# Streamed weights in half pieces, with six places in the opening and four later, and one more head's query weights kept

**Profile.** How to read it: one execution, slowest core, us unless ns; L and a number is a source line. 1 busy time by engine, 2 the same in 40 slices (tenths; PEclk the granted TensorE clock), 3 DMA queues, 4 the chain that set the end, 5 groups by cost and what they waited for, 6 DMA issues and landing times.

```text
span 1561.3 us, 12663 instructions
## 1 busy us (share of the span) xinstructions
PE 1290.6 (83%) x3716; PEld 636.4 (41%) x3716; DVE 1114.9 (71%) x2468; ACT 587.3 (38%) x1605; POOL 594.9 (38%) x529
## 2 busy tenths in 40 slices
PE   8997999989879898889767898888756877877776
PEld 3454555444435444445333454444422323322222
DVE  0226779767888776888898776788888866767654
ACT  0321333364356455543243243333333433333322
POOL 0001334444344433444344443454445443443331
PEclk9998999999999999999889999999998999999999
DMA  8456999999999999999999999999999999999995
GB/s 274 172 164 240 386 400 380 378 414 417 412 411 416 416 415 421 413 398 418 408 376 415 415 415 416 420 417 410 422 422 421 406 415 421 422 422 421 421 422 233
DMA packets 118757, 604.38 MB, mean 387 GB/s; under 512 B 13713, under 2 KB 37281, under 8 KB 53025
## 3 DMA queue, kind: packets, MB, share of 16 engines
q0 software_dynamic: 73728, 536.90, 83.5%
q1 hardware_dynamic: 44960, 66.68, 12.2%
HBM read 601.45 MB, written 2.10 MB: 387 GB/s over the span
## 4 chain that ended last, share of the span: by engine, by line
DMA 42%; PE 36%; DVE 10%; issue 5%; ACT 5%; POOL 1%; SPq 0%; DVEq 0%; POOLq 0%; ACTq 0%
DMA ring<-in_experts_dram,idx 36%; PE bank L907 15%; DMA linear_sb<-in_experts_dram,idx 5%; PE bank L875 4%; PE bank L652 4%; DVE ring L1425 3%; PE bank L681 3%; PE bank L649 2%; PE bank L683 2%; DVE acc L1441 2%; DMA wst<-in_w_query_dram 2%; POOL ring L627 1%; ACT small L1167 1%; ACT diag L1173 1%; PE bank L843 1%
## 5 line engine op out<-in xcount | busy, mean ns | idle before, releaser
L907 PE MATMUL bank<-ring,diag 128*128 128x512 f32 x1472 | 717.7, 627 | 200.1 <-ACT diag L1173 197.1
L627 POOL DMA_INDIRECT ring<-in_experts_dram,idx x460 | 529.3, 1151 | 853.8 <-PE bank L907 502.3
L907 PEld LDWEIGHTS bank<-ring,diag 128*128 128x128 f32 x1472 | 277.4, 198 | 578.2 <-ACT diag L1173 295.4
L1425 DVE CUSTOM_DVE_ANT_0 ring<-ring,linear_sb 128x1024 f32<-128x1024 f32 x227 | 275.2, 1222 | 142.9 <-DMA ring<-in_experts_dram,idx 141.9
L1425 DVE CUSTOM_DVE_ANT_0 ring<-ring,x_first 128x1024 f32<-128x1024 f32 x233 | 280.8, 1221 | 103.3 <-DMA ring<-in_experts_dram,idx 102.4
L1163 ACT ACTIVATE small<-small 128x2 f32<-128x2 f32 x255 | 51.8, 203 | 630.1 <-DVE small L1425 629.7
L1173 ACT ACTIVATE diag<-ident,small 128x128 f32<-128x128 f32 x410 | 147.7, 396 | 8.3
L1167 ACT ACTIVATE small<-small 128x1 f32<-128x1 f32 x510 | 122.4, 287 | 8.4
L1441 DVE SCALAR_TENSOR_TENSOR acc<-ring,small,acc 128x1024 f32<-128x1024 f32 x92 | 117.6, 1279 | 6.5 <-DVE small L1415 4.9
L907 PE MATMUL bank<-linear_sb,diag 128*128 128x512 f32 x176 | 88.2, 626 | 21.3 <-ACT diag L1173 21.3
L964 ACT ACT_TABLE_LOAD x52 | 66.7, 1283 | 86.8 <-DVE small L1387 32.5
(11 more groups left out here) (198 smaller groups left out, 1211.2 us busy)
## 6 DMA issues: line engine op xcount, KB each, us to landing
wst<-in_w_query_dram SPq DMA_DIRECT2D x21, 1024.0 KB, 25.9
wst<-in_w_out_dram SPq DMA_DIRECT2D x12, 1024.0 KB, 12.0
ring<-in_w_in_dram SPq DMA_DIRECT2D x4, 2048.0 KB, 10.5
wst<-in_w_in_dram SPq DMA_DIRECT2D x8, 1024.0 KB, 14.0
ring<-in_experts_dram,idx POOLq DMA_INDIRECT x460, 14.7
ring<-in_xT_dram SPq DMA_DIRECT2D x4, 512.0 KB, 7.2
wst<-in_w_in_dram SPq DMA_DIRECT2D x4, 512.0 KB, 8.0
wst<-in_w_in_dram SPq DMA_DIRECT2D x1, 2048.0 KB, 9.1
```

The source lines that it names most:

```text
L627: g.indirect_dma_start(rows[s], None, experts, bass.IndirectOffsetOnAxis(ap=idx[:, col:col + 1], axis=0)).then_inc(landed[s], 16)
L907: mm = t.matmul(bank[n][:], diag[:, s, :], rows[s][:, D + n * 512:D + (n + 1) * 512], start=VALS[m] == (VALS[b * SLOTS - 1] if b else 0) + ...
L1425: ins = v.tensor_tensor_reduce(u, u, x_sb[b], 1.0, 0.0, ALU.mult, ALU.add, dots[:, t:t + 1])
```

**Timings so far.**

| | before |
|---|---|
| median of three runs | 1562.65 us (1559.49 to 1563.29) |
| the profiled execution | 1563.33 us, of which the span is 1561.3 us |
| PE busy | 1290.6 us (83%) |
| DVE busy | 1114.9 us (71%) |
| ACT, POOL busy | 587.3 and 594.9 us (38% each) |
| mean granted clock of TensorE | 0.961 |
| data moved by DMA | 604.38 MB, of it 536.90 MB on the gathers' queue and 66.68 MB on the hardware queue |
| the chain that ended last, by engine | DMA 42%, PE 36%, DVE 10%, issue 5%, ACT 5% |
| loads of w_query into wst | 21 of 1024 KB |

**Reference program.**

```python
def hybrid_mixer(x, w_in, w_gla_gate, b_gla_gate, gla_norm_g, sb_norm_g, w_out):
    proj = x @ w_in                                   # (512, 3088)
    q_g, k_g, v_g, g_g, a_lr, q_s, k_s, v_s = jnp.split(proj, SPLIT_POINTS, axis=-1)
    log_a = log_sigmoid(a_lr @ w_gla_gate + b_gla_gate) / GLA_GATE_TEMP
    o_gla = rms_norm(gla_mixer(q_g, k_g, v_g, log_a), gla_norm_g) * silu(g_g)   # 4 heads, chunks of 64
    o_sb = rms_norm(stick_breaking(q_s, k_s, v_s), sb_norm_g)                   # 8 heads, causal
    return jnp.concatenate([o_gla, o_sb], axis=-1) @ w_out                      # (1024, 1024)

def peer_ffn(x, w_query, sub_keys, expert_u, expert_v):
    qry = (xt @ w_query).reshape(T, 8, 2, 128)        # w_query (1024, 2048): 256 columns a head
    scores = einsum('thpc,hpnc->thpn', qry, sub_keys) # 2 x 128 keys a head
    # top 16 of each half, top 16 of the 256 sums: 16 experts a head, 128 a token
    h = gelu(einsum('tkd,td->tk', expert_u[idx], x))
    return einsum('tk,tkd->td', gate * h, expert_v[idx])

x = layer_norm(ALPHA * x + hybrid_mixer(x, ...), ln1_g, ln1_b)
x = layer_norm(ALPHA * x + peer_ffn(x, ...), ln2_g, ln2_b)
```

**Patch.** A piece is now loaded as two halves of 512 KB, each with a place of its own. A place is refilled when the half before in it has been read. There are six places up to the start of the second pass; then the loads take turns in four of them, and the other two (2 x 1024 floats a partition) take the sixth head's w_query columns, loaded once, after the last halves that lay there. The query step makes the first four of the eight contraction steps for its blocks and then the last four. 

```diff
--- before.py
+++ after.py
@@ -31,9 +31,9 @@
 GROUP = 2
 TICKS = SLOTS // GROUP
 LAST = NB * TICKS - 1
-PIECE = 2048
-WST = 3
-KEPT = 7
+PIECE = 1024
+WST, HALVES = 6, 4
+KEPT = (7, 5)
 ZB = 3
 SP_BUFS = W_BUFS = 4
 PARTS = 4
@@ -337,9 +337,24 @@
 for _step, _arg in PLAN:
     _seen[_step] = _seen.get(_step, 0) + 1
     ORD[_step, _arg] = _seen[_step]
-PIECES = [_s for _s in PLAN if not (_s[0] == "query" and _s[1][1] == KEPT) and
+PIECES = [_s for _s in PLAN if not (_s[0] == "query" and _s[1][1] in KEPT) and
           (_s[0] in ("mix", "query") or (_s[0] == "p2" and _s[1][1] % 4 == 0))]
 PIECE_AT = {_s: _i for _i, _s in enumerate(PIECES)}
+PLAIN = [_s for _s in PIECES if _s[0] != "p2"]
+
+
+HALF_AT, HALF_PREV, HALF_USE, LAST_IN = [], [], [], {}
+_queue = [(s, None) for s in (4, 5, 0, 1, 2, 3)]
+for _n in range(2 * len(PIECES)):
+    _s, _m = _queue.pop(0)
+    while _s >= HALVES and PIECES[_n // 2][0] == "p2":
+        LAST_IN[_s] = _m
+        _s, _m = _queue.pop(0)
+    HALF_AT.append(_s)
+    HALF_PREV.append(_m)
+    HALF_USE.append(1 if _m is None else HALF_USE[_m] + 1)
+    _queue.append((_s, _n))
+HALF_NEXT = {_m: _n for _n, _m in enumerate(HALF_PREV) if _m is not None}
 
 
 def hybrid_layer(nc, x, xT, w_in, w_gate, b_gate, gains, w_out, ln, w_query, keysT, experts, out):
@@ -400,7 +415,7 @@
         wa = wst[:, 4096:4096 + KC * RANK].rearrange("p (k n) -> p k n", k=KC)
         wg = wst[0:RANK, 4096 + KC * RANK:4096 + KC * RANK + 2 * P]
         rows = [ring[:, i * 2 * D:(i + 1) * 2 * D] for i in range(RING)] + [linear_sb[:, 6144:8192]]
-        piece = [wst[:, i * PIECE:(i + 1) * PIECE] for i in (2, 0, 1)]
+        piece = [wst[:, i * PIECE:(i + 1) * PIECE] for i in range(WST)]
 
         qsT = stick_sb[:, 0:2048].rearrange("p (h t) -> p h t", h=4)
         ksT = stick_sb[:, 2048:4096].rearrange("p (h t) -> p h t", h=4)
@@ -423,7 +438,9 @@
 
         osT_of = [osT[:], osT[:], osT[:], ogT[:, 0]]
         x_sb = [x_first[:], linear_sb[:, 0:1024], x_first[:], linear_sb[:, 5120:6144]]
-        kept = linear_sb[:, 1024:3072].rearrange("p (k n) -> p k n", k=KC)
+
+        kept = [linear_sb[:, 1024:3072].rearrange("p (k n) -> p k n", k=KC),
+                wst[:, HALVES * PIECE:WST * PIECE].rearrange("p (k n) -> p k n", k=KC)]
         sp = [sp_sb[:, i * 512:(i + 1) * 512] for i in range(SP_BUFS)]
         wT_late = [linear_sb[:, 3072 + i * 512:3584 + i * 512] for i in range(W_BUFS)]
 
@@ -464,7 +481,9 @@
             sem(n) for n in ("wa_in", "ln1_in", "ln2_in", "keys_in", "gT_in", "bg_in"))
         x_in = [sem(f"x_in{i}") for i in range(3)]
         piece_in = [sem(f"piece_in{i}") for i in range(WST)]
-        ln2_spread, kept_in = sem("ln2_spread"), sem("kept_in")
+        ln2_spread = sem("ln2_spread")
+        kept_in = [sem(f"kept_in{i}") for i in range(len(KEPT))]
+        half_used = sem("half_used")
         act_steps, dve_steps, pool_steps, made = (sem(n) for n in ("act_steps", "dve_steps", "pool_steps", "made"))
         proj_done, ev_done = sem("proj_done"), sem("ev_done")
         heads_turned, heads_copied, rest_in, p2_done, p2_copied = (
@@ -500,18 +519,28 @@
             def load_w(g):
                 sp_eng.dma_start(w_buf[g], w_v[:, :, COLS[g]:COLS[g] + 512]).then_inc(w_in_sem[g], 16)
 
-            def load_piece(i):
-                step, (b, j) = PIECES[i]
+            def load_half(n):
+                step, (b, j) = PIECES[n // 2]
+                s, half = HALF_AT[n], n % 2
                 if step == "mix":
-                    src = wo_v[:, 2 * j:2 * j + 2, :]
-                    dst = piece[i % WST].rearrange("p (k n) -> p k n", k=2)
+                    src, dst = wo_v[:, 2 * j + half, :], piece[s]
                 elif step == "p2":
-                    src = w_v[:, j:j + 4, COLS[b]:COLS[b] + 512]
-                    dst = piece[i % WST].rearrange("p (k n) -> p k n", k=4)
+                    src = w_v[:, j + 2 * half:j + 2 * half + 2, COLS[b]:COLS[b] + 512]
+                    dst = piece[s].rearrange("p (k n) -> p k n", k=2)
                 else:
-                    src = wq_v[:, :, j * QW:(j + 1) * QW]
-                    dst = piece[i % WST].rearrange("p (k n) -> p k n", k=KC)
-                sp_eng.dma_start(dst, src).then_inc(piece_in[i % WST], 16)
+                    src = wq_v[:, 4 * half:4 * half + 4, j * QW:(j + 1) * QW]
+                    dst = piece[s].rearrange("p (k n) -> p k n", k=4)
+                sp_eng.dma_start(dst, src).then_inc(piece_in[s], 16)
+
+            def load_next(n, used, count):
+
+                if n in HALF_NEXT:
+                    sp_eng.wait_ge(used, count)
+                    load_half(HALF_NEXT[n])
+                elif n == max(LAST_IN.values()):
+                    sp_eng.wait_ge(used, count)
+                    h = KEPT[-1]
+                    sp_eng.dma_start(kept[-1], wq_v[:, :, h * QW:(h + 1) * QW]).then_inc(kept_in[-1], 16)
 
             def load_ln(dst, first, done):
                 for i in range(2):
@@ -534,12 +563,13 @@
             sp_eng.dma_start(keys[:], keysT).then_inc(keys_in, 16)
             sp_eng.dma_start(x_sb[0], x_v[0]).then_inc(x_in[0], 16)
             sp_eng.wait_ge(u_ready, 2)
-            load_piece(0)
+            load_half(0)
+            load_half(1)
             sp_eng.wait_ge(proj_done, TILE_AT["qs", 0] + 1)
             load_w("vs")
             sp_eng.wait_ge(proj_done, TILE_AT["ks", 0] + 1)
-            load_piece(1)
-            load_piece(2)
+            for n in range(2, WST):
+                load_half(n)
             sp_eng.wait_ge(qk_ready, 1)
             load_ln(ln1, 0, ln1_in)
             with nc.allow_non_contiguous_dma(reason="the last norm's gains and shifts by channel"):
@@ -548,13 +578,16 @@
                     sp_eng.dma_start(ln2T[:, a * KC:(a + 1) * KC], row).then_inc(ln2_in, 16)
 
             for step, arg in PLAN:
-                if step == "query" and arg[1] == KEPT:
+                if step == "query" and arg[1] in KEPT:
                     continue
-                if step in ("mix", "query") or (step == "p2" and arg[1] % 4 == 3):
-                    n = PIECE_AT[step, (arg[0], arg[1] - 3) if step == "p2" else arg]
-                    if n + WST < len(PIECES):
-                        sp_eng.wait_ge({"mix": mixed, "query": q_done, "p2": p2_done}[step], ORD[step, arg])
-                        load_piece(n + WST)
+                if step in ("mix", "query"):
+                    n = 2 * PIECE_AT[step, arg]
+                    load_next(n, half_used, PLAIN.index((step, arg)) + 1)
+                    load_next(n + 1, {"mix": mixed, "query": q_done}[step], ORD[step, arg])
+                elif step == "p2":
+                    if arg[1] % 2:
+                        n = 2 * PIECE_AT[step, (arg[0], arg[1] // 4 * 4)] + arg[1] % 4 // 2
+                        load_next(n, p2_done, ORD[step, arg])
                 elif step == "load_rest":
                     sp_eng.wait_ge(mixed, ORD["mix", (0, 1)])
                     sp_eng.wait_ge(u_ready, 2)
@@ -565,7 +598,7 @@
                 elif step == "load_late":
                     sp_eng.wait_ge(go_ready, 2 * NB)
                     sp_eng.dma_start(x_sb[1], x_v[1]).then_inc(x_in[1], 16)
-                    sp_eng.dma_start(kept, wq_v[:, :, KEPT * QW:(KEPT + 1) * QW]).then_inc(kept_in, 16)
+                    sp_eng.dma_start(kept[0], wq_v[:, :, KEPT[0] * QW:(KEPT[0] + 1) * QW]).then_inc(kept_in[0], 16)
                 elif step == "load_x":
                     if arg == 2:
                         sp_eng.wait_ge(dot_done, TICKS)
@@ -663,8 +696,13 @@
                     mm = t.transpose(bank[HEADS_T_BANK[g]][:, j * P:(j + 1) * P], tokens[g][:, j * P:(j + 1) * P], ident[:])
                 mm.then_inc(heads_turned, 1)
 
+            def arrived(n):
+
+                pe.wait_ge(piece_in[HALF_AT[n]], 16 * HALF_USE[n])
+                return piece[HALF_AT[n]]
+
             def project_rest(g, k):
-                n = PIECE_AT["p2", (g, k // 4 * 4)]
+                n = 2 * PIECE_AT["p2", (g, k // 4 * 4)] + k % 4 // 2
                 if k == 0:
                     pe.wait_ge(p2_copied, PASS_2.index(g))
                     pe.wait_ge(rest_in, 16 * KC)
@@ -672,9 +710,7 @@
                         pe.wait_ge(x1T_copied, 1)
                         pe.wait_ge(mix_used, 1)
                         pe.wait_ge(oT_copied, 2)
-                if k % 4 == 0:
-                    pe.wait_ge(piece_in[n % WST], 16 * (n // WST + 1))
-                w = piece[n % WST].rearrange("p (k n) -> p k n", k=4)[:, k % 4, :]
+                w = arrived(n).rearrange("p (k n) -> p k n", k=2)[:, k % 2, :]
                 for j in range(3 if g in ("gg", "vs") else 4):
                     bk = bank[PASS_2_BANK + j]
                     if g in ("gg", "vs"):
@@ -833,17 +869,16 @@
                     else:
                         pe.wait_ge(gla_copied, 2)
                 pe.wait_ge(oT_copied, ORD["copy_oT", (blocks[-1], q // 2)])
```

(34 more changed lines are left out.)

**Outcome.** Slower: a run takes 0.62% more time than it did.

The changed kernel takes 1568.64 us (median of 20 runs) against 1559.17 us for the kernel before (median of 20 runs, the three earlier ones among them): a ratio of 1.0062, 95% interval 1.0054 to 1.0070. It is slower by 0.62%, some 9.7 us by the ratio and 9.5 us by the medians. The profiled execution of the changed kernel has a span of 1568.0 us, and a run of 1569.99 us.

The account below looks back on a forecast made before the run. From about 300 us the DMA engines were taken to bound the kernel. 1562.65 us less 5.5 of saved traffic plus 2 for PE delay, semaphore waits and late halves gave 1559.15, say 1559 us, range 1553 to 1566.

Parts of the forecast that it names:

- The traffic saved, 5.5 us: Sixth head's w_query columns fetched once, not three times: two 1024 KB loads fewer in the DMA-bound stretch, 5.5 us less.
- Nothing to gain in the opening: In the opening PE waits for no streamed piece, so six half places find nothing to shorten there.
- The fifth head's query of the first pass, near 264 us, waits 2 to 3 us more than before: Second half lands near 268.5 us, wanted at about 263: 2 to 3 us more than the old 3.38 us wait.
- Its price at the end: Part of the PE delay near 264 us reaches the end as empty DMA time, inside a 2 us term.
- All other late halves, in the same 2 us: Semaphore waits and late halves elsewhere, counted together with the delay near 264 us as 2 us added.
- The strongest way to a slower kernel: Halves land no sooner than whole pieces, PE and ring stall, 15 us lost: about 1572 us; slower by over 0.3%: 0.15.

**Why the prediction was wrong.**

The prediction was 1559 us: 5.5 us saved by two loads less, 2 us lost to late halves, from 1562.65 us, the median of the three runs known then. The kernel took 1568.6 us. Twenty runs put the kernel before at 1559.2, so that 1559 looks like "no change" is chance: 3.5 us of gain were forecast, and the kernel became slower by 0.62%, 9.7 us.

**The main cause of the slowdown is the shorter lookahead of the weight loads, two pieces instead of three: PE waits for them at two queries, 6.9 us near 264 us (3.4 before) and 8.9 us near 726 us (none before), and the DMA engines run out of gathers behind each wait. Both waits together cost 12 to 13 us at the end, of which the kernel before had already paid some; the saved traffic gives back 4.2 us.** Numbers: with six half places to the end, and the old traffic, the kernel took 1556.3 us; the changed kernel with the load of the waiting query near 726 us left out took 1561.2, with that near 264 us left out 1557.9, with both 1551.3, and with an equal load left out that nobody waited for 1566.3.

- *The traffic saved, 5.5 us.* Right: the kernel before without two such loads took 4.2 us less (ratio 0.9973, 0.9961 to 0.9986, which is 2.2 to 6.1 us).
- *Nothing to gain in the opening.* It held: the opening has no waits for a streamed piece before or after.
- *The fifth head's query of the first pass, near 264 us, waits 2 to 3 us more than before.* This mechanism was forecast, with the issue times near 247 and 255 us (measured 247.5 and 255.9) and 13 us to land (measured 13.8 and 13.7). PE waited 6.9 us instead of 3.4, 3.5 us more, and finished the query at 273.5 us instead of 269.1.
- *Its price at the end.* This term, 2 us with all other late halves, was mis-sized. Leaving out that load took away 7.6 us beyond its traffic, more than the 6.9 us that PE waited. That is not the price of the change alone: it holds the 3.4 us of wait that the kernel before had too, and in that run the other wait, near 726 us, was shorter as well (5.9 us against 10.0). With the load near 726 us already left out, leaving out this one too gave 9.8 us, 7 to 8 beyond its traffic. The kernel with six places, which has neither wait, was 2.6 us faster than the kernel before, so what the old wait had cost is some 2.6 us by estimate, and about 5 us of the 7.6 are new.

  A wait also costs clock. In the stretch of the wait the granted clock fell, and the matmuls that followed ran at half speed, 3.78 us for eight where eight took 1.96 us ahead of the wait. Near 264 us this is hardly new: there the kernel before took 5.38 us for sixteen behind its wait, where the sixteen near 726 us took 3.62. Windows of the changed kernel, the wait (263.4) and what came behind it (269.7, 273.5), and 728.9 and 735.8 for the other:

```profile
263.40:269.60 6.20, 0.02 (x1) 0.00 (x0) 5.88 (x11) 0.41 (x2) 0.00 (x0) 0.79 0.94 381
269.70:273.40 3.70, 3.70 (x9) 2.98 (x10) 1.74 (x4) 0.00 (x0) 0.00 (x0) 0.50 0.02 7
273.50:280.00 6.50, 6.50 (x19) 3.53 (x19) 1.28 (x1) 1.36 (x5) 1.88 (x2) 0.98 0.67 216
...
728.90:735.70 6.80, 0.08 (x1) 0.00 (x0) 3.15 (x6) 0.00 (x0) 0.00 (x0) 0.50 1.02 408
735.80:739.40 3.60, 3.60 (x9) 2.88 (x10) 0.00 (x0) 0.00 (x0) 0.00 (x0) 0.50 0.31 124
```

  The same query in the kernel before, behind its shorter wait:

```profile
264.00:267.70 3.70, 3.70 (x12) 2.97 (x11) 3.50 (x6) 0.00 (x0) 0.00 (x0) 0.60 1.03 418
267.70:273.00 5.30, 5.30 (x18) 3.22 (x17) 3.42 (x6) 1.36 (x5) 1.59 (x2) 0.96 0.74 260
```

  The clock column reads 0.50, the 1.2 GHz level, where the engine had stood still. The Trainium skill says in "TensorE: Matmul & The Clock Gate", Part 1 on the clock gate, that the throttled state is the default and activity releases it. The trace agrees: the clock is 0.50 in the second wait, and behind the first it is 0.50 at first and 0.98 from 273.5 us on, when PE had been busy again.

  The DMA share beside it shows how the wait reaches the end. While PE waits the gathers already in flight keep the engines at 0.94 to 1.02; PE frees no place of the ring meanwhile, so they run out, and the share is 0.02 for the 3.7 us behind the first wait and 0.31 behind the second. In the kernel before it was still 1.03 for the first 3.7 us of the query, and 0.74 over the 5.3 us after them.
- *All other late halves, in the same 2 us.* **This is the step that failed.** The prediction priced the lookahead where the old trace already showed a wait, and let every other late load share the lump with it. It missed the seventh head's query of the second pass, which follows two mix steps. Before, its load was issued at 677.6 us, 48 us ahead of its use; with two pieces of lookahead instead of three it is issued at 710.6 us, 14 us ahead of the time when PE wants it, and a wait that did not exist before appears, 2.2 and 6.8 us. It cost 5.1 us at the end by itself. GpSimd's timeline shows the gathers stop: from 700 to 760 us the largest gap ahead of a gather is 17.09 us, where before it is 8.81 us, and 3.54 us in the place that answers to it. Near 264 us the gap is 13.38 us, against 8.97 before.

```profile
275.69 0.94 POOL L660 DMA_INDIRECT ring<-in_experts_dram,idx  x1 [13.38 <-PE bank L945]
...
723.97 1.46 POOL L660 DMA_INDIRECT ring<-in_experts_dram,idx  x1 [0.30 <-issue]
742.52 1.28 POOL L660 DMA_INDIRECT linear_sb<-in_experts_dram,idx  x1 [17.09 <-PE bank L945]
```

- *The strongest way to a slower kernel.* It was named as halves that land no sooner than whole pieces. In the median over the kernel that is not what happened (15.8 us against 25.9), though from 400 to 560 us, where nothing waited for them, it nearly did (24.6 us against 26.0). Its other half, that PE stands near 264 us and the ring stalls with it, is what happened, and the kernel ended between the forecast and the 1572 us named for this case.

The sum does not close. With the wait of the kernel before taken off it is -4.2 + 12.5 - 2.6 = 5.7 us, and 9.7 were measured. The 4 us that are missing are about as much as the uncertainty of the terms together. The half of w_in that came 1.1 us late near 228 us, in no term of this sum, is one candidate; how much it costs stays open.

**What to carry to other kernels.**

When a stream of loads gets fewer places, go through every consumer in the order of the plan: time of issue with the new lookahead, plus the landing time that this kind of load has in that stretch, against the time of use. A trace of before that shows no wait only says that the old lookahead was enough; the tight places are where short-spaced consumers (here two mix steps, or p2 steps) stand ahead of a slow load. And a wait of the consuming engine in a stretch that the DMA engines bound is not free for being off the bottleneck: if it frees the places of the gather ring, the gathers run dry at its end, and 1 MB of traffic saved (2 us here) buys only a small wait.

**What the runs showed of the hardware.**

The time to land of a streamed load beside full gathers went with the kind of load, and was longest for the shortest rows: before, 1024 KB took 25.9 us for w_query (rows of 1 KB), 14.0 us for w_in (2 KB) and 12.0 us for w_out (4 KB), while the gathers' packets are 536.90 MB / 73728 = 7.3 KB. With 512 KB the three took 15.8, 7.6 and 8.9 us, so half a piece of w_query took longer than a whole piece of either of the others. These are medians over different stretches of the kernel. The Trainium skill says in "DMA: Bandwidth & Descriptors", section "Queues, rings and completion order", that an engine goes round between the queue rows it has work for, a packet at a time. The trace agrees in direction: 1024 KB in rows of 1 KB took 25.9 us beside the long packets of the gathers, and in rows of 2 KB 14.0; no run here took the rows' length by itself.

Splitting made 36 more loads, each of which adds 16 small packets (576), and the two loads saved took 2048 packets away: 44960 less 43488 is 1472, as it should be. The split alone, with six places and 41 more loads, gave 45616, that is 656 or 41 times 16 more. With two whole loads left out and nothing else changed the queue had 42880 packets, 1040 less for each, which is one for each of its 1024 rows and the 16. These small packets cost nothing that shows, for the kernel with halves and six places was 0.17% faster than the one with whole pieces.
